# Where the modulation columns and gate rows of a two-block transformer kernel are made, and three modulation rows moved into a feed-forward layer

## What was changed

Rows 3 (shift of feed-forward layer 0) and the three rows 6, 7 and 9 change their stage: row 3 is summed in the second attention instead of the first, and rows 6, 7 and 9 (both columns of the second layer's attention, and its feed-forward shift) in feed-forward layer 0, whose loads, VectorE loop and end get the extra work. The columns of the second block's attentions are made behind the second token tile's projection, in another bank, copied out by ScalarE. The gates 5, 8 (behind the attention of layer 0) and 11 (layer 1) are made between the transposes of the two token tiles, copied out by ScalarE, and their bias and gain are applied inside the feed-forward loop. In the gate and up matmuls the 512-column matmul becomes two of 256 columns that add into the same bank, and VectorE's reduction of the two halves goes.

```diff
@@ constants
-MOD_N = (4, 6, 2)
-MOD_FIRST = (0, 4, 10)
-MOD_SUMS = (0, 32, 80, 96)
-MOD_COLS = ((0, 1, 3), (4, 6, 7, 9), (10,))
+MODS = ((0, 1, 2), (3, 4, 5, 8), (6, 7, 9), (10, 11))
+STAGE = (0, 1, 3)
+MOD_SUMS = (0, 24, 56, 80, 96)
+MOD_LOADED = ((0, 0, 0), (8, 8, 8, 0), (16, 16, 16), (24, 24))
+MOD_COLS = ((0, 1), (3, 4), (6, 7, 9), (10,))
 MOD_GATES = ((2,), (5, 8), (11,))
...
+        msum = sb("mod_sums", [P, 24])
+        gate_sums = [OT[:, 4 * n:4 * n + 4, :].rearrange("p k t -> p (k t)") for n in range(2)]
...
@@ loads (SP): feed-forward loads
-                with sp.Fori(1, FT // 2 - 1) as i:
+                def two_tiles(i):
                     for s in range(2):
                         sp.wait_ge(wlo_ready, i * 2 + (FT * L + s))
                         ffn_weights(L, i * 2 + (s + 1), 1 - s)
                         sp.wait_ge(dlo_ready, i * 2 + (FT * L + s - 1))
                         ffn_down(L, i * 2 + s, s)
+                if L == 0:
+                    sp.wait_ge(mod_summed, MOD_SUMS[2])
+                    for r in range(3):
+                        mod_row(2, r, 0)
+                    with sp.Fori(1, KD) as i:
+                        two_tiles(i)
+                        for r in range(3):
+                            sp.wait_ge(mod_summed, i * 3 + (MOD_SUMS[2] - 2 + r))
+                            mod_row(2, r, i)
+                with sp.Fori(KD if L == 0 else 1, FT // 2 - 1) as i:
+                    two_tiles(i)
...
@@ TensorE: turn_rows
+                        if k > 2 and t == 0 and c == 6:
+                            pe.wait_ge(modfin_read, k - 1)
                         last = pe.transpose(PS[:, 4 + c // 2, (c % 2) * T + t * P:(c % 2) * T + (t + 1) * P],
                                             src[:, t, c * P:(c + 1) * P], ident[:, :])
...
+                    if k in (3, 5) and t == 0:
+                        for n in range(len(MOD_GATES[k // 2])):
+                            modulation_gate(k // 2, n)
...
@@ TensorE: modulation columns, gates, output projection
-            def modulation_columns(p):
+            def modulation_columns(st):
-                pe.wait_ge(mod_summed, MOD_SUMS[p + 1])
-                for n, m in enumerate(MOD_COLS[p]):
-                    r = m - MOD_FIRST[p]
+                pe.wait_ge(mod_summed, MOD_SUMS[st + 1])
+                for n, m in enumerate(MOD_COLS[st]):
+                    acc = macc[st][MODS[st].index(m)]
                     for k in range(KD):
-                        last = mm(bank(4, 1, at=KD * n + k), macc[p][r][:, k * P:(k + 1) * P], ones[:, 0:1], start=True,
+                        last = mm(bank(7, 1, at=KD * n + k), acc[:, k * P:(k + 1) * P], ones[:, 0:1], start=True,
                                   stop=True)
...
-                    pe.wait_ge(modfin_gates, (0, 1, 3)[p] + n)
+                    pe.wait_ge(x_updated, 4 * p - 1 + n)
...
-                    last = mm(bank((0 if p == 0 else 6) + h), ones[:, :], macc[p][r][:, h * HALF:(h + 1) * HALF], start=True, stop=True)
+                    last = mm(bank(2 * n + h), ones[:, :], acc[:, h * HALF:(h + 1) * HALF], start=True, stop=True)
...
-                modulation_columns(p)
-                modulation_gate(p, 0)
-                if p == 1:
-                    project_part(p, 1, 0, 4)
-                    modulation_gate(p, 1)
-                    project_part(p, 1, 4, NG).then_inc(y_done, 1)
-                else:
-                    project_part(p, 1, 0, NG).then_inc(y_done, 1)
-                pe.wait_ge(modfin_read, p + 1)
-                pe.wait_ge(modfin_gates, (1, 3, 4)[p])
+                project_part(p, 1, 0, NG).then_inc(y_done, 1)
+                modulation_columns(STAGE[p])
...
@@ TensorE: feed-forward
-                            mm(bank(4 + 2 * s + c), hi[:, c, k, :].bitcast(F32R),
-                               xs[:, k, :, :].bitcast(F32R), start=(k == 0), stop=False,
-                               skip_group_check=True)
+                            for part in range(2):
+                                mm(bank(4 + 2 * s + c, T), hi[:, c, k, :].bitcast(F32R),
+                                   xs[:, k, part, :].bitcast(F32R), start=(k == 0 and part == 0), stop=False,
+                                   skip_group_check=True)
...
-                            last = mm(bank(c, T, at=T), hi[:, c, k, :].bitcast(F32R), xs[:, k, 1, :].bitcast(F32R),
-                                      start=(k == 0), stop=(k == KD - 1), skip_group_check=True)
+                            last = mm(bank(c, T), hi[:, c, k, :].bitcast(F32R), xs[:, k, 1, :].bitcast(F32R),
+                                      start=False, stop=(k == KD - 1), skip_group_check=True)
...
+                pe.wait_ge(gate_sum_ready, 3 + L)
                 gate_up_first()
...
                 down(FT - 1, 1, end=True)
+                if L == 0:
+                    modulation_columns(2)
...
@@ ScalarE
+            def column_sums(st):
+                n = KD * len(MOD_COLS[st])
+                act.wait_ge(modfin_cols, st + 1)
+                fn(msum[:, 0:n], bank(7, n), ACT.Copy).then_inc(modfin_read, 1)
+
+            def gate_rows_out(p):
+                for n in range(len(MOD_GATES[p])):
+                    act.wait_ge(modfin_rows, 2 * p + n)
+                    fn(gate_sums[n], banks(2 * n, D), ACT.Copy).then_inc(gate_sum_ready, 1)
...
                 squares(x_row, (x_updated, 4 * L + 1), (x_updated, 4 * L + 2))
+                if L == 1:
+                    column_sums(2)
...
                 squares(product, (y_done, 2 * L + 3), (y_done, 2 * L + 4))
-                squares(x_row, (x_updated, 4 * L + 3), (x_updated, 4 * L + 4))
+                squares(x_row, (x_updated, 4 * L + 3))
+                column_sums(STAGE[L + 1])
+                squares(x_row, None, (x_updated, 4 * L + 4))
+                gate_rows_out(L + 1)
                 columns(3 + 2 * L, gsc[:, L, 8:16], shc[:, L, 8:16], split="first")
...
@@ VectorE
-            def modulation_gate(p, n):
+            def gate_gain(p, n):
...
-                tt(banks(6, D), banks(6, D), bmod_rows[p][:, n, :], ALU.add)
+                tt(gate_sums[n], gate_sums[n], bmod_rows[p][:, n, :], ALU.add)
                 dve.drain()
-                tt(gain, banks(6, D), gain, ALU.mult).then_inc(modfin_gates, 1)
+                tt(gain, gate_sums[n], gain, ALU.mult)
...
             for L in range(2):
-                for t in range(TT):
-                    normed_rows(2 + 4 * L, t)
+                normed_rows(2 + 4 * L, 0)
+                if L == 1:
+                    modulation_columns(2)
+                normed_rows(2 + 4 * L, 1)
...
                 attention(1 + L)
-                modulation_columns(1 + L)
-                for n in range(2 - L):
-                    modulation_gate(1 + L, n)
                 weights_low(L, 0, 0)
                 for t in range(TT):
                     if t == 1:
                         normed_rows(4 + 4 * L, 0)
                     add_normed(3 + 4 * L, t, gtg[L][:, 0, :])
+                modulation_columns(STAGE[L + 1])
                 normed_rows(4 + 4 * L, 1)
...
-                    gate, up = gu[:, s, 0, :], gu[:, s, 1, :]
-
-                    dve.tensor_reduce(gu[:, s, :, :], PS[:, at:at + 2, :].rearrange("p c (h t) -> p c t h", h=2),
-                                      AX_X, ALU.add)
-                    dve.drain()
+                    gate, up = bank(at, T), bank(at + 1, T)
...
-                for s in range(2):
-                    ffn_tile(s, s, False, s + 2)
-                    down_low(L, s + 1, 1 - s)
-                with dve.Fori(1, FT // 2 - 1) as i:
+                def two_tiles(i, rows=False):
                     for s in range(2):
-                        ffn_tile(i * 2 + s, s, True, i * 2 + (s + 2))
+                        first = isinstance(i, int) and i == 0
+                        ffn_tile(i * 2 + s, s, not first, i * 2 + (s + 2))
                         down_low(L, i * 2 + (s + 1), 1 - s)
+                        if rows:
+                            modulation_rows(2, i, (2,) if s else (0, 1))
+
+                two_tiles(0, L == 0)
+                with dve.Fori(1, KD) as i:
+                    two_tiles(i, L == 0)
+                gate_gain(1 + L, 0)
+                two_tiles(KD)
+                if L == 0:
+                    gate_gain(1, 1)
+                two_tiles(KD + 1)
```

More of the change, by code:

```diff
@@ L39 @@
 NEG = -1e30
-MOD_N = (4, 6, 2)
-MOD_FIRST = (0, 4, 10)
-MOD_SUMS = (0, 32, 80, 96)
-MOD_COLS = ((0, 1, 3), (4, 6, 7, 9), (10,))
+MODS = ((0, 1, 2), (3, 4, 5, 8), (6, 7, 9), (10, 11))
[3 more added lines that the diff above has]
+MOD_COLS = ((0, 1), (3, 4), (6, 7, 9), (10,))
 MOD_GATES = ((2,), (5, 8), (11,))
-R_WO, R_ACC, R_GTG1, R_BMOD = 0, 8192, 20480, 22528
+R_WO, R_FFN, R_ACC, R_GTG1, R_BMOD = 0, 5120, 8192, 20480, 22528
 R_PAIR = (18432, 14336)
@@ L126, in chunk @@
             return R[:, at:at + D]
[L128 to L131, removed]
```

(78 more changed lines are left out.)

## The program it belongs to

```python
c_act = silu(c)
for i in range(2):
    mod = c_act @ w_mod[i] + b_mod[i]                    # 1024 -> 6 x 1024
    sh_a, sc_a, gt_a, sh_f, sc_f, gt_f = split(mod, 6)   # modulation rows 6*i .. 6*i+5
    h = rmsnorm(x, g_mix_pre[i]) * (1 + sc_a) + sh_a
    o = attention(h @ w_qkv[i]) @ w_o[i]                 # 16 heads; layer 1 with forget gates
    x = x + gt_a * rmsnorm(o, g_mix_post[i])
    h = rmsnorm(x, g_ffn_pre[i]) * (1 + sc_f) + sh_f
    gate, up = h @ w_ffn_gate[i], h @ w_ffn_up[i]        # 1024 -> 2816, 22 tiles of 128
    y = (silu(causal_conv3(gate)) * up) @ w_ffn_down[i]
    x = x + gt_f * rmsnorm(y, g_ffn_post[i])
```

## Baseline

| | |
|---|---|
| median of 3 runs | 1849.5 us (1843.38 to 1852.05) |
| profiled execution | 1847.68 us, span 1845.9 us |
| mean granted TensorE clock | 0.975 |
| TensorE busy | 1752.4 us, 95% of the span |
| VectorE busy | 846.9 us, 46% |
| TensorE waiting for the split activations of VectorE (L952 <- L1898), whole span | 7.3 us |
| feed-forward layer 0, 1350 to 1400 us | TensorE 50.00, VectorE 41.92, ScalarE 19.42 us busy; DMA 0.64, 188 GB/s |
| attention to feed-forward layer 0, 1250 to 1300 us | TensorE 41.62 us busy, granted clock 0.77 |
| experts, 240 to 260 us | TensorE 20.00 us busy; DMA 1.01, 430 GB/s |

### Profiler output for the unedited kernel

The page is one execution under the profiler, slowest core; times in us unless marked ns, Lnnn a source line. Parts: engine busy times, 40 slices in busy tenths (PEclk is TensorE's granted clock), DMA queues, the critical chain, the costliest instruction groups (busy, mean ns, idle before and its releaser), DMA issues.

```text
span 1845.9 us, 22615 instructions
## 1 busy us (share of the span) xinstructions
PE 1752.4 (95%) x8356; PEld 1016.0 (55%) x8356; DVE 846.9 (46%) x1442; ACT 459.9 (25%) x685; POOL 21.7 (1%) x68
## 2 busy tenths in 40 slices
PE   7999999999999999999999979998999979979997
PEld 5875433333333333333333327765888868758886
DVE  2544323223223223131322333553888758658886
ACT  2221111111111111111111114552443355433342
POOL 1000000000000000000000000000000000000000
PEclk9997999999999999999999999997999989989999
DMA  7998999999999999999999996980666359626662
GB/s 254 337 358 305 414 425 428 428 428 428 428 427 428 428 427 429 428 427 429 428 428 428 427 392 231 340 284 23 182 193 182 104 176 291 216 58 204 181 194 68
DMA packets 199549, 585.44 MB, mean 317 GB/s; under 512 B 10828, under 2 KB 151444, under 8 KB 174516
## 3 DMA queue, kind: packets, MB, share of 16 engines
q1 hardware_dynamic: 196416, 583.58, 81.8%
q10 hardware_dynamic: 3092, 1.30, 0.3%
HBM read 583.78 MB, written 1.08 MB: 317 GB/s over the span
## 4 chain that ended last, share of the span: by engine, by line
issue 98%; POOL 1%; POOLq 0%; DVE 0%; DVEq 0%
POOL stats L603 1%; POOLq L602 0%; DVE x_rows L1649 0%; POOLq L575 0%; DVE ps L1647 0%; DVEq L1648 0%; POOL mask_causal L576 0%; POOL mask_strict L576 0%; POOL identb L576 0%; POOL uinc L576 0%; POOL ustrict L576 0%; POOL ltri L576 0%; POOL flip L576 0%; POOLq L597 0%; POOL scratch L598 0%
## 5 line engine op out<-in xcount | busy, mean ns | idle before, releaser
L1770 DVE TENSOR_TENSOR scratch<-ps,scratch 128x512 f32<-128x512 f32 x32 | 22.1, 692 | 644.6 <-PE ps L1080 644.6
L1068 PE MATMUL ps<-big,scratch 128*64 128x512 f32 x1360 | 300.5, 594 | 13.3 <-DMA big<-in_moe_w_gate_up 12.4
L911 PE MATMUL ps<-x_split,w_split 128*128 128x512 f32 x672 | 239.2, 398 | 0.0
L1068 PEld LDWEIGHTS ps<-big,scratch 128*64 128x64 f32 x1360 | 95.7, 137 | 213.0 <-issue 182.6
L914 PE MATMUL ps<-x_split,w_split 128*128 128x256 f32 x672 | 188.6, 281 | 0.0
L1068 PE MATMUL ps<-weights_and_columns,scratch 128*64 128x512 f32 x688 | 152.4, 594 | 5.6 <-DMA weights_and_columns<-in_moe_w_gate_up 5.6
L1097 PE MATMUL ps<-big,scratch 128*64 128x512 f32 x704 | 155.9, 595 | 0.0
L911 PEld LDWEIGHTS ps<-x_split,w_split 128*128 128x128 f32 x672 | 126.3, 188 | 31.3 <-DVE w_split L1459 0.4
L1354 ACT ACTIVATE scratch<-ps 128x1024 f32<-128x1024 f32 x32 | 32.8, 1025 | 435.7 <-PE ps L1068 435.7
L952 PE MATMUL ps<-down_split,act_split 128*128 128x512 f32 x528 | 129.9, 395 | 7.3 <-DVE act_split L1898 7.3
L914 PEld LDWEIGHTS ps<-x_split,w_split 128*128 128x128 f32 x672 | 126.9, 189 | 1.6
(11 more groups left out here) (339 smaller groups left out, 2217.7 us busy)
## 6 DMA issues: line engine op xcount, KB each, us to landing
big<-in_moe_w_gate_up SPq DMA_DIRECT2D x85, 2048.0 KB, 31.7
big<-in_moe_w_down SPq DMA_DIRECT2D x44, 2048.0 KB, 32.2
weights_and_columns<-in_moe_w_gate_up SPq DMA_DIRECT2D x41, 2048.0 KB, 30.4
weights_and_columns<-in_moe_w_down SPq DMA_DIRECT2D x20, 2048.0 KB, 34.7
weights_and_columns<-in_w_ffn_gate SPq DMA_DIRECT2D x44, 512.0 KB, 4.0
weights_and_columns<-in_w_ffn_up SPq DMA_DIRECT2D x44, 512.0 KB, 5.3
weights_and_columns<-in_w_ffn_down SPq DMA_DIRECT2D x44, 512.0 KB, 4.7
big<-in_w_mod SPq DMA_DIRECT2D x32, 512.0 KB, 7.8
```

The lines of the kernel that those rows point to most:

```text
L911: mm(bank(4 + 2 * s + c), hi[:, c, k, :].bitcast(F32R), xs[:, k, :, :].bitcast(F32R), start=(k == 0), stop=False, skip_group_check=True)
L1068: last = mm(bank(n, HALF, slice(CAP * c, CAP * (c + 1))), xeT[:, k, :], w[k][:, c * D + n * HALF:c * D + (n + 1) * HALF], start=(k == 0), ...
```

## Measured

Run time went down by 1.2%.

The changed kernel takes 1823.3 us (median of 4 runs, 1822.46 to 1825.66), beside 1846.44 us (1842.8 to 1852.05) for the kernel before in the same comparison. The ratio is 0.9877, with a 95% interval of 0.9861 to 0.9894: 1.2% faster. The profiled execution has a span of 1820.6 us, 25.3 us less than the 1845.9 us of before.

The account below looks back on a forecast made before the run. TensorE was taken to bound the places that the change touches; 14.7 + 3 + 4 - 4 - 2 = 15.7 us less, plus 0.8 us for the clock, made 16.5 us and 1833 us, with 1823 to 1844 us for 8 in 10.

Parts of the forecast that it names:

- The gap of layer 0: Between attention and feed-forward layer 0: 17.2 us of TensorE work leave, 2.5 us come back with the gates, 14.7 us less.
- the 0.8 us for the clock: Added to the sum of 15.7 us for a TensorE clock that falls less, making 16.5 us.
- The gap of layer 1: Between attention and feed-forward in layer 1: columns and a gate, 3.7 us, leave; about 0.7 us return; 3 us less.
- The feed-forward loops: Both feed-forward layers: split matmuls lose 4 us over 672 pairs; the lost reduction gives 4 us back from TensorE's waits.
- The delay by the columns behind feed-forward layer 0: Behind feed-forward layer 0: 48 column matmuls of the moved rows, 8.7 us, mostly inside the norm's waits; 2 us delay left.
- The step that missed: Start of the kernel up to the experts: no term in the sum; only that the experts keep their pace.
- The strongest rival: Feed-forward layer 0: moved rows make VectorE the pace, 8.7 us of columns fully on the path; about 1850 us; slower 0.06.

## Looking back

### Why the prediction was right, and which of its steps missed

The forecast was 1833 us, with 1823 to 1844 us as the range; 1823.3 us is faster, as foretold, but only 0.3 us inside that range. The four runs of the changed kernel lie 3.2 us apart, so that it came out inside is partly luck. The forecast stood 16.5 us below 1849.5 us, and the span shrank by 25.3 us: of the 8.8 us between them, 4.55 us are the front of the kernel, which had no term, 1.80 us the columns behind feed-forward layer 0, 1.14 us the feed-forward loops, and 0.84 and 0.52 us the two gaps, all to the same side. The main cause of the 25.3 us less of span is the gap between the attention and the feed-forward part of layer 0: it shrank from 45.67 to 29.33 us, 16.34 us. The rest are 4.55 us that were won before and in the experts, 3.52 us in the same gap of layer 1, and about 1 us in the feed-forward loops.

**The gap of layer 0 was sized well: 14.7 us forecast, and 0.8 us for the clock, 16.34 us measured.** The forecast added up what left the front of the second projection, 17.2 us, and took 2.5 us back for the gates; the 0.8 us for the clock came from no row. Up to the end of the second projection the gap lost 17.18 us (34.61 to 17.43 us), of which 0.45 us is a half of that projection that had taken 7.48 instead of 7.03 us; behind it 0.84 us came back (11.06 to 11.90 us). The columns' return had no term at all: with 32 of them behind the projection that was nearly right, with 64 it would have missed by 4.47 us. The runs showed that two things share the gain. With the new order and all rows in their old stages the gap is 33.80 us; with the moved rows and the old order it is 37.20 us; with both it is 29.33 us. So the order alone takes 11.87 us off and the rows alone 8.47 us; they overlap, as both save on the same 64 columns, and the rows add 4.47 us to the order: 64 columns behind the projection took 8.88 us, and ScalarE waited 6.56 us for them, while 32 took 3.63 us and fitted into the norm's waits. By the timed runs each part alone is worth half a per cent (0.9946 and 0.9947 of the time before, both with the new feed-forward matmuls), and both are worth 1.2%.

**A part of the columns' price was the clock.** In the kernel before, the granted clock fell while TensorE worked on 64 columns, and came back while the second projection ran (windows of the kernel before):

```profile
1247.00:1252.00 5.00, 5.00 (x34) 5.00 (x34) 0.00 (x0) 1.39 (x3) 0.74 (x2) 0.71 0.00 0
1252.00:1258.00 6.00, 6.00 (x30) 6.00 (x30) 0.00 (x0) 0.00 (x0) 0.00 (x0) 0.50 0.00 0
1258.00:1262.00 4.00, 4.00 (x7) 1.93 (x8) 0.63 (x6) 0.00 (x0) 0.00 (x0) 0.50 0.00 0
1262.00:1269.00 7.00, 7.00 (x17) 3.04 (x16) 2.46 (x2) 0.00 (x0) 0.00 (x0) 0.95 0.00 0
```

A row has the stretch, its length and the busy time of TensorE, of its weight loads and of the other engines; its last three figures are the granted clock, the DMA share and GB/s. At 0.50 (the level of 1.2 GHz) a column matmul took 0.20 us (30 in 6.00 us), and the 64 took 0.18 us on average (11.59 us); 32 of them after the change took 0.113 us each (3.63 us), at a granted clock of 1.00 (2.4 GHz). At that pace 64 would take about 7.3 us, so some 4.3 us of the 11.59 us were the clock, an estimate from these rows. The Trainium skill, "TensorE: Matmul & The Clock Gate", section "What's actually happening", says that the throttled clock is the default and activity releases it. The trace agrees in so far as 512-column matmuls brought the clock back; it adds that here the clock fell while the records show TensorE 6.00 of 6.00 us busy with one-column matmuls.

**The gap of layer 1 was right:** 3 us forecast, 3.52 us measured (32.00 to 28.48 us). With the old order it is 32.00 us even with the moved rows, and with the new order and unmoved rows it is 28.07 us, so here it is the order alone.

**The feed-forward loops were right in both directions.** Splitting the 512-column matmul was to cost 4 us in all and to give 4 us back at the first and last tiles. The 0.007 us that it took for each of 672 pairs make 4.7 us, which it wrote as 4. A tile now takes 8.50 us instead of 8.39 us, 4.6 us in 42 tiles, and TensorE's wait for the activations of VectorE fell from 7.3 to 1.8 us; the loops got 0.39 and 0.75 us shorter.

**The delay by the columns behind feed-forward layer 0 was oversized:** 2 us forecast, none measured. The forecast priced the 48 columns at 8.7 us and let 2 us of them through; they took 6.52 us, and the stretch from the last down matmuls of that layer to the next projection matmul is 22.52 us, beside 22.70 us before. It was the waits that held them, and not only their pace: with the old order, and with the reduction put back, they took 8.26 and 8.24 us, and the stretch 22.85 and 22.81 us.

**The step that missed is the front of the kernel, which the forecast counted as zero.** With one row less in the first attention, 16 column matmuls (8 columns of two passes) left the routing ahead of the experts, and the first expert matmul came 8.69 us earlier. Of these, 4.87 us lie between the last head's projection of the first attention and the first expert matmul (44.91 to 40.04 us): the columns there went from 10.13 us (3.00, 1.87 and 5.26 us; from 160 to 170 us at a granted clock of 0.50) to 3.93 us. This part is the row: three traces with the row in the first attention have 44.88 to 44.92 us there, and three without it 40.04 to 42.00 us. The other 3.82 us were won in the first 35 us of the kernel, where eight matmuls wait for the load of a bias (the kernel before, and then the changed one):

```profile
28.83 6.20 PE L700 MATMUL ps<-scratch,flip 128*128 128x512 f32 x8 [5.50 <-DMA scratch<-bias_scratch]
```

```profile
27.53 3.67 PE L726 MATMUL ps<-scratch,flip 128*128 128x512 f32 x8 [2.64 <-DMA scratch<-bias_scratch]
```

They start 1.30 us earlier and take 2.53 us less, at a granted clock of 1.00 instead of 0.59 (28.83 to 35.00 us before, 27.53 to 31.20 us after). The earlier start goes with the row: the load landed after 10.5 to 11.2 us in the three traces with the row moved, and after 11.8 to 11.9 us in the others. The clock does not: with the moved rows and the old order these matmuls took 6.51 us, so what decides it stays open. With row 3 alone put back the first expert matmul came at 177.67 instead of 169.90 us, and the kernel took 1827.5 us. That time's interval touches the one of the change, so the traces show the row's part in the routing, while the 4 us by this row in the whole time are only made likely. The experts took 2.10 us back (929.65 us before and 931.75 us after, from their first matmul to the first transpose behind them, at an unchanged 428 GB/s), and the second attention 2.04 us, where the first projections ran at the lower clock for longer (12.65 instead of 10.60 us). 4.55 us were left.

**The strongest rival, VectorE as the pace of feed-forward layer 0, was closer than its place in the forecast.** In it the moved rows make VectorE the slowest engine of that loop, and it was priced at about 10 us. From 1300 to 1400 us VectorE was 70.9 us busy with the new matmuls and no moved rows, and 91.8 us with the moved rows. With the reduction put back, and all else as in the change, that layer took 21.98 us longer, and the kernel 1846.7 us, as long as before. With the change VectorE is about 46 of 50 us busy there and just keeps up (TensorE is 50.00 us busy); with the reduction it is again 46 of 50 us busy, and TensorE waits 19.9 us for it. So the new matmuls, which win next to nothing in the loop without moved rows (0.75 us in layer 1; no run had them as the only change), are what let the moved rows in. The Trainium skill, "Perfetto Trace Analysis", section "Identifying the Most-Contended Engine", takes VectorE's share of occupied time as a fair measure of how near it is to its limit. The traces agree, with the addition that the limit of this loop is at 46 of 50 us, 92%, since its dependent operations leave steps of 0.2 us between them.

### What to carry to other kernels

Work that must only be ready some steps later belongs behind the last thing that the chain waits for; but look at whether the wait that is to hold it is long enough, as 32 columns fitted and 64 did not. When work moves into a loop that another engine paces, add it to the time of the engine that takes it, and count an engine with chained small operations as full well below 100%: here 92% was all. A change that wins nothing where it stands can be what makes room for one that does, so undo the parts one by one before dropping any.

### What the runs showed of the hardware that was not expected

The granted clock of TensorE fell to 0.50 in the middle of unbroken work on one-column matmuls: 64 of them took 11.59 us in the kernel before, and with the new order and unmoved rows 64 took 8.88 us, the clock at 1.00 up to 1264 us and at 0.50 from 1266 us on. It stayed at 1.00 for 32 of them (3.63 us), but with the moved rows and the old order it was 0.61 in the 4 us behind these. A 512-column matmul cut into two of 256 columns, with the weights loaded twice, cost 0.007 us for each pair (0.11 us in a tile of 16 pairs): the loads of 0.19 us were hidden at a pace of 0.12 us per matmul.
